# Handovers between the mixers, the routers and the experts: z of the convolution in halves, W's first piece split one stage earlier, row turns placed ahead of warm-ups, the last table places written in the experts' block

**Profile.** The page is one execution under the profiler, slowest core; times in us unless marked ns, Lnnn a source line. Parts: engine busy times, 40 slices in busy tenths (PEclk is TensorE's granted clock), DMA queues, the critical chain, the costliest instruction groups (busy, mean ns, idle before and its releaser), DMA issues. The chain is left out here.

```text
span 1914.3 us, 29515 instructions
## 1 busy us (share of the span) xinstructions
PE 1761.6 (92%) x11404; PEld 1418.1 (74%) x11404; DVE 1195.4 (62%) x1776; ACT 906.8 (47%) x1143; POOL 329.0 (17%) x267
## 2 busy tenths in 40 slices
PE   8999999878999999799999959999999979999990
PEld 6888888856667787588887747888877758888770
DVE  3324544477666455698988864454544459898884
ACT  5212342434434422488888743131221148888870
POOL 0000000021000011344443200000001124444320
PEclk9999999989999999899999969999999979999995
DMA  5433333811000343799999782121234289999977
GB/s 199 152 124 127 113 110 115 177 35 55 2 2 2 123 173 141 297 357 374 375 374 372 301 280 74 33 66 33 77 108 177 99 344 351 384 385 372 366 281 273
DMA packets 145840, 373.36 MB, mean 195 GB/s; under 512 B 41014, under 2 KB 75966, under 8 KB 120974
## 3 DMA queue, kind: packets, MB, share of 16 engines
q1 hardware_dynamic: 114134, 308.34, 44.0%
q0 software_dynamic: 22368, 45.47, 6.7%
q10 hardware_dynamic: 9216, 17.93, 2.5%
HBM read 330.11 MB, written 75.10 MB: 212 GB/s over the span
## 5 line engine op out<-in xcount | busy, mean ns | idle before, releaser
L1516 PE MATMUL ex_ps_h<-even_split 128*128 128x512 f32 x768 | 194.7, 403 | 7.6 <-DVE even_split L1646 7.5
L1516 PE MATMUL ex_ps_h<-odd_split 128*128 128x512 f32 x768 | 194.5, 403 | 7.1 <-DVE odd_split L1646 7.1
L1516 PEld LDWEIGHTS ex_ps_h<-even_split 128*128 128x128 f32 x768 | 142.1, 191 | 44.4 <-DVE even_split L1646 11.0
L1516 PEld LDWEIGHTS ex_ps_h<-odd_split 128*128 128x128 f32 x768 | 142.5, 191 | 43.5 <-DVE odd_split L1646 9.7
L586 PE MATMUL in_ps<-in_w_hi,in_xT_hi 128*128 128x512 f32 (+1 forms) x440 | 170.3, 387 | 0.4 <-DVE in_xT_lo L464 0.2
L586 PE MATMUL in_ps<-in_w_lo,in_xT_hi 128*128 128x512 f32 (+1 forms) x440 | 167.0, 379 | 0.0
L586 PE MATMUL in_ps<-in_w_hi,in_xT_lo 128*128 128x512 f32 (+1 forms) x440 | 165.4, 376 | 0.0
L1925 PE MATMUL conv_ps<-conv_xT_hi,conv_w_hi 128*128 128x512 f32 x384 | 152.0, 396 | 3.1 <-DVE conv_w_lo L1851 3.1
L1925 PE MATMUL conv_ps<-conv_xT_lo,conv_w_hi 128*128 128x512 f32 x384 | 151.1, 394 | 0.0
L1925 PE MATMUL conv_ps<-conv_xT_hi,conv_w_lo 128*128 128x512 f32 x384 | 151.0, 393 | 0.0
L473 DVE TENSOR_SCALAR in_stage<-in_ps,in_rstd 128x512 f32<-128x512 f32 (+1 forms) x56 | 40.0, 715 | 156.5 <-PE in_ps L586 156.5
(11 more groups left out here) (384 smaller groups left out, 4011.2 us busy)
## 6 DMA issues: line engine op xcount, KB each, us to landing
all_region<-in_moe_w_gate SPq DMA_DIRECT2D x16, 1024.0 KB, 9.9
all_region<-in_moe_w_up SPq DMA_DIRECT2D x16, 1024.0 KB, 18.7
all_region<-in_moe_w_down SPq DMA_DIRECT2D x16, 1024.0 KB, 13.8
experts_w_gu<-in_moe_w_gate SPq DMA_DIRECT2D x16, 1024.0 KB, 9.9
experts_w_gu<-in_moe_w_up SPq DMA_DIRECT2D x16, 1024.0 KB, 20.8
experts_w_d<-in_moe_w_down SPq DMA_DIRECT2D x16, 1024.0 KB, 16.2
slot_rows<-slots SPq DMA_DIRECT2D x32, 512.0 KB, 7.2
all_region<-in_ev_w_in SPq DMA_DIRECT2D x12, 1024.0 KB, 6.5
```

The lines of the kernel that those rows point to most:

```text
L1516: last = pe.matmul(ps_h[:, u % 2, :], a[:, u % 2, k, :], w[:, k, :], start=(k == 0 and j == 0), stop=(k == KT - 1 and j == 2))
```

**Starting point.**

- median of 3 runs: 1922.55 us (1921.46 to 1923.53)
- the profiled execution: 1915.91 us, span 1914.3 us
- TensorE busy: 1761.6 us (92%)
- VectorE, ScalarE, GpSimd busy: 62%, 47%, 17%
- mean traffic with HBM over the span: 212 GB/s
- 900 to 1000 us, experts of layer 0: TensorE busy 100.00 us, DMA share 0.96 to 0.97
- 1550 to 1914 us, experts of layer 1 and the end: TensorE busy 310.62 of 364 us, DMA share 0.88
- 1535 to 1540 us, end of the second router: TensorE busy 0.74 us of 5, granted clock 0.50

**Reference program.**

```python
def odd_mixer(xn, w_in, conv_w, conv_b, w_out):
    gate_b, gate_c, h = jnp.split(xn @ w_in, 3, axis=-1)
    u = gate_c * h
    y = conv(u, conv_w) + conv_b          # causal, depthwise, width 3
    return (gate_b * y) @ w_out           # z = gate_b * y

def reference(...):
    h = x
    for layer in range(DEPTH):
        xn = rms_norm(h, mix_norm_g[layer])
        h = h + (even_mixer(xn, ...) if layer % 2 == 0 else odd_mixer(xn, ...))
        xn = rms_norm(h, ffn_norm_g[layer])
        h = h + hierarchical_moe(xn, ...)  # top-1 of 4 groups, top-2 of its 8 experts:
    return h                               # (silu(x @ w_gate) * (x @ w_up)) @ w_down
```

**Change tried.** In the convolution, the last chunk's z is made and split in two halves of 512 columns, each as its product ends, and the first piece of W is split in the same block, into a place that the first two of the convolution's weights have left; its weights are now three tensors instead of one. W's second column block is requested at the end of that block, and TensorE ends it with eight warm-ups. The route block of layer 1 begins without warm-ups. For the first tile, the matmuls on the high part of a piece of W come first and those on the low part behind them. In layer 0 the route block begins with 7 warm-ups, then the turning of the first rows (the attended part first, then the retained part, whose load it waits for), then 8 warm-ups, where it had 24 warm-ups and then the turning. VectorE takes the router's constants behind the first residual addition. At the block's end: 5 warm-ups instead of 8, the last tile's places are written to the table from a lasting buffer in the experts' block, the low part of expert 0's second piece is made there too, and in layer 1 only expert 1's weights are requested ahead (`begun=2`). Two small buffers are placed so that the others begin at multiples of 128 bytes.

```diff
     def projection(self):
-        half = 2 * KT * COLS
-        return [self.all[:, j * half:(j + 1) * half].rearrange("p (b k n) -> p b k n", b=2, k=KT) for j in range(2)]
+        piece = KT // 2 * COLS
+        return [[self.part(at * piece, KT // 2, COLS) for at in places] for places in ((6, 0, 1, 2), (7, 3, 4, 5))]
...
+    def place_first_piece(self, m):
+        with m.nc.sbuf_tensor("first_piece", [P, 2, KT // 2, COLS], F32R, side="right") as piece:
+            pass
+        self.piece_0 = [piece[:, q, :, :] for q in range(2)]
...
+    def last_to_table(self, pool):
+        for c in range(2):
+            pool.indirect_dma_start(
+                out=self.rows_of_table, out_offset=bass.IndirectOffsetOnAxis(ap=self.last_dest[:, c:c + 1], axis=0),
+                in_=self.last_codes[:, c, :], in_offset=None).then_inc(self.listed, 16)
...
-                else:
-                    ahead.load(sp, 1)
...
                 sp.wait_ge(multiplied, CB * NT)
-                for e in (1, 2):
+                for e in range(1, data.begun):
...
+                pool.wait_ge(dest_ready, NT)
                 pool.wait_ge(lists.ready, 1)
                 for e in range(2):
                     lists.gather(pool, e, data.xg[e], last_token)
-                to_table(NT - 1)
...
-                dve.wait_ge(consts_loaded, 16 * 6)
-                dve.wait_ge(places_ready, 1)
-
-                dve.tensor_tensor(wr[:], wr[:], gains_T[:].unsqueeze(2).to_broadcast([P, KT, NL]), ALU.mult).then_inc(wr_ready, 1)
                 for t in range(NT):
+                    if t == 0 and rows is not None:
+                        rest_of_rows(1)
                     add_residual(t, 0)
                     if t:
                         norm(t - 1)
-                    if rows is not None and t + 1 < NT:
+                    if rows is not None and 0 < t < NT - 1:
                         rest_of_rows(t + 1)
+                    if t == 0:
+                        dve.wait_ge(consts_loaded, 16 * 6)
+                        dve.wait_ge(places_ready, 1)
+                        dve.tensor_tensor(wr[:], wr[:], gains_T[:].unsqueeze(2).to_broadcast([P, KT, NL]), ALU.mult
+                                          ).then_inc(wr_ready, 1)
...
-                for piece in range(2):
-                    hi, lo = data.parts[piece]
-                    dve.wait_ge(data.piece_hi[piece], 1)
-                    dve.tensor_tensor(lo, data.raw(piece, 0), hi.bitcast(F32), ALU.subtract).then_inc(data.piece_lo[piece], 1)
+                hi, lo = data.parts[0]
+                dve.wait_ge(data.piece_hi[0], 1)
+                dve.tensor_tensor(lo, data.raw(0, 0), hi.bitcast(F32), ALU.subtract).then_inc(data.piece_lo[0], 1)
...
+                    if t == 0:
+                        pe.wait_ge(w_high, p + 1)
+                        for k in ks:
+                            for j, a in enumerate((hi, lo)):
+                                pe.matmul(ps_o[:, t % 2, cols], a[:, k, :], w_hi[p][:, k % HALF, :],
+                                          start=(k == 0 and j == 0), stop=False)
+                        pe.wait_ge(w_low, p + 1)
+                        for k in ks:
+                            last = pe.matmul(ps_o[:, t % 2, cols], hi[:, k, :], w_lo[p][:, k % HALF, :],
+                                             start=False, stop=(k == KT - 1))
...
                 if rows is not None:
-                    warm_up(pe, ps_o[:, 1, 0:P], cst.ident[:], cst.ident[:], 24)
+                    warm_up(pe, ps_o[:, 1, 0:P], cst.ident[:], cst.ident[:], 7)
                     turn_rows(0)
-                else:
-                    warm_up(pe, ps_o[:, 1, 0:COLS], xT_hi[:, 0, 0:P], xT_hi[:, 0, 0:COLS], 12)
+                    warm_up(pe, ps_o[:, 1, 0:P], cst.ident[:], cst.ident[:], 8)
...
-                warm_up(pe, ps_o[:, 0, 0:COLS], cst.ident[:], hT[:, (NT - 2) % 2, 0:COLS // P, :].rearrange("p k n -> p (k n)"), 8)
+                warm_up(pe, ps_o[:, 0, 0:COLS], cst.ident[:], hT[:, (NT - 2) % 2, 0:COLS // P, :].rearrange("p k n -> p (k n)"), 5)
...
-                for u in range(data.lent, B):
+                for u in range(data.begun, B):
                     if u == data.lent:
                         sp.wait_ge(gathered[1], 16)
...
+        w_01 = m.sb("w_01", [P, 2, 2, KT, P], F32R, side="right")
+        w_2 = m.sb("w_2", [P, 2, KT, P], F32R)
+        w_hi, w_lo = [[w_01[:, q, 0, :, :], w_01[:, q, 1, :, :], w_2[:, q, :, :]] for q in range(2)]
+        first_hi, first_lo = ahead.piece_0
+        first_raw = ahead.raw[0][:, 0:KT // 2, :]
...
                 ahead.load(sp, 0)
+                for j in range(3):
+                    sp.wait_ge(lo_ready[j], KT)
+                ahead.load(sp, 1)
...
+                def finish_chunks():                      # VectorE; ScalarE has its counterpart
+                    dve.wait_ge(ahead.high, 1)
+                    dve.tensor_tensor(first_lo, first_raw, first_hi.bitcast(F32), ALU.subtract).then_inc(ahead.low, 1)
+                    dve.wait_ge(z_hi, KT - 1)
+                    for half in range(2):
+                        at = slice(half * COLS, (half + 1) * COLS)
+                        dve.wait_ge(*((half_product, KT) if half == 0 else (product[2], KT)))
+                        dve.tensor_tensor(z_sb[:, at], y_sb[:, at], ps[:, 2, at], ALU.mult).then_inc(z_ready, 1)
+                        dve.wait_ge(z_hi, KT + half)
+                        dve.tensor_tensor(zT_lo[:, KT - 1, at], z_sb[:, at], zT_hi[:, KT - 1, at].bitcast(F32), ALU.subtract
+                                          ).then_inc(z_lo, 1)
...
+                pe.wait_ge(r_ready, 1)
+                warm_up(pe, ps_r[:, 0:COLS], xT_hi[:, 0, 0:P], xT_hi[:, 0, 0:COLS], 8)
...
+            last_places = top.sb("last_places", [P, 24], I32, side="right")
             cst = Constants(top)
             gates = top.sb("gates", [P, 2 * NT])
             most = top.sb("most", [P, 1], I32)
+            mix_gains_T = top.sb("mix_gains_T", [P, KT])
```

More of the change, by code:

```diff
@@ L190, in __init__ @@
         self.loaded = m.sems("first_loaded", 4)
+        self.high, self.low = m.sem("first_high"), m.sem("first_low")
+    def place_first_piece(self, m):
+        with m.nc.sbuf_tensor("first_piece", [P, 2, KT // 2, COLS], F32R, side="right") as piece:
+            pass
+        self.piece_0 = [piece[:, q, :, :] for q in range(2)]
     def load(self, sp, b):
@@ L689, in raw, with lend @@
         return self.down[buffer] if piece == 2 else self.gu[buffer][:, :, piece * (KT // 2):(piece + 1) * (KT // 2), :]
-    def lend(self, gates, downs, rows=None):
+    def lend(self, gates, downs, rows=None, begun=3):
         self.gu += gates
         self.down += downs
+        self.begun = begun
         self.lent_rows = rows
@@ L719, with __init__ @@
 class Lists:
-    def __init__(self, m, table, xn_dram):
+    def __init__(self, m, table, xn_dram, last_places):
         self.idx = m.sb("idx", [P, NE, 2], I32)
@@ L725, in __init__ @@
         self.gathered = m.sems("gathered", EXPERT_BUFFERS)
-        self.table = table.rearrange("(s e) c -> s e c", e=NE)
+        self.rows_of_table, self.table = table, table.rearrange("(s e) c -> s e c", e=NE)
+        self.last_codes = last_places[:, 0:4].rearrange("p (c n) -> p c n", c=2)
+        self.last_dest = last_places[:, 4:6]
         self.xn_dram = xn_dram
@@ L756, in project_and_route @@
         w_hi, w_lo = data.split.projection()
+        if rows is None:
+            w_hi[0], w_lo[0] = ahead.piece_0
         h = m.sb("h", [P, RS, D])
@@ L791, in project_and_route @@
         raw_loaded = ahead.loaded
-        w_high, w_low, consts_loaded = m.sem("w_high"), m.sem("w_low"), m.sem("consts_loaded")
+        w_high, w_low, consts_loaded = ahead.high, ahead.low, m.sem("consts_loaded")
         res_loaded, h_stored, xn_stored = m.sems("res_loaded", RS), m.sems("h_stored", RS), m.sems("xn_stored", 2)
@@ L932, in _ @@
                 else:
-                    for p in range(2 * CB):
+                    for p in range(1, 2 * CB):
                         high(p)
@@ L1055, in _ @@
                 dve.memset(eps[:], EPS).then_inc(eps_ready, 1)
-                low(0)
                 if rows is not None:
+                    low(0)
                     rest_of_rows(0)
@@ L1111, in multiply @@
                         pe.wait_ge(h_ready, 2 * (t - 2) + b + 1)
-                    cols = slice(b * COLS, (b + 1) * COLS)
-                    if t == 0:
-                        pe.wait_ge(w_low, 2 * b + half + 1)
+                    cols, p = slice(b * COLS, (b + 1) * COLS), 2 * b + half
                     if rows is not None:
@@ L1119, in multiply @@
                         hi, lo = xT_hi[:, :, t * P:(t + 1) * P], xT_lo[:, :, t * P:(t + 1) * P]
[L1120 to L1123, removed]
+                    ks = range(half * HALF, (half + 1) * HALF)
+                    if t == 0:
[8 more added lines that the diff above has]
```

(49 more changed lines are left out.)

32 lines of the change are left out of this document (18 added, 14 removed).

**Predicted.** TensorE was taken as the limit nearly everywhere, so time at four handovers counts: 4.5 + 3.4 + 6 = 13.9 us, discounted to 12.5 for busy DMA engines. Predicted 1910 us, between 1903 and 1917.5, with chance 0.89 for faster.

**Outcome.** Change in run time: -1.1%.

| | before | changed |
|---|---|---|
| median, us | 1922.01 (1916.65 to 1923.53, 4 runs) | 1897.28 (1894.68 to 1906.18, 4 runs) |
| ratio of the two | | 0.9892 (95% interval 0.9868 to 0.9916), 16 to 25 us less, 20.8 by the ratio |
| profiled execution, span | 1914.3 us | 1894.8 us |

A forecast was written before the change was run, and what follows sets the result against it.

The forecast's parts named there:

- The placement: Placement of buffers at multiples of 128 bytes: nothing certain was expected of it.
- The entry into layer 1's route: Handover from convolution to layer 1's route: earlier barrier and ready first piece of W; 4.5 us taken.
- the barrier's 1.4 us: Into layer 1's route: with z in halves the barrier comes about 1.4 us earlier.
- the 0.9 us of the issues taken out ahead of them: Into layer 1's route: the router's constants lose one load ahead of them, 0.9 us.
- the 6.7: Into layer 1's route: useful matmuls could start near 1412.2 instead of 1418.86, 6.7 us earlier.
- The entry into layer 0's route: Layer 0's route: turning after 7 warm-ups instead of 24 brings the rows' first low part near 642.8, 3.4 us.
- The two ends: End of each layer's route: three fewer warm-ups, GpSimd's table writes leave the block; 3 us each, 6 in all.
- held back 0.4 us an end for the gathered rows: Routes' ends: 3 us taken of the warm-ups' 3.4, as gathered rows must land before the turning.
- the forecast's remark that they would crowd the rows: Layer 1's route end: expert 2's weights, no longer requested ahead, no longer crowd the gathered rows.
- The discount of 1.4 us: Experts, DMA engines over 95% busy in long stretches: the summed gain of 13.9 us is discounted to 12.5.
- The feared slower outcome: Layer 1's experts bound by weight stream: expert 2's deferred 3 MB cost about 8 us, giving about 1928; slower had chance 0.04.

**Why the kernel became 21 us faster, and why the prediction fell short.**

The main cause is the handovers at both ends of the two routes, the blocks between mixer and experts. They became 16.1 us shorter in the profiles: layer 0's route went from 146.3 to 140.3 us, and the stretch from the convolution's last product to the experts' first turning of gathered rows from 142.9 to 132.7 us. With the placement of before put back and the handovers left as changed, those stretches stayed at 140.2 and 132.6 us and the kernel was still 13.5 us (9 to 17) faster than before, although its convolution had become slower (231.1 ns a matmul instead of 226.8). The second cause is the placement of the buffers: put alone into the kernel before, it took 6.3 us (3 to 10) off. 16.1 and some 4 to 6 make the measured 20.8 us (16 to 25).

Point by point, against a forecast of 12.5 us (4.5 into layer 1's route, 3.4 into layer 0's, 6 at the two routes' ends, less 1.4 for busy DMA engines, and nothing for the placement at multiples of 128 bytes):

- **The placement was priced at nothing, with no reason given. This step failed.** Before, buffers that began 96 bytes past a multiple of 128 fed the same runs of matmuls as buffers at a multiple. With all at a multiple, the first stage's 512-column matmuls came 227.4 ns apart instead of 231.4. Over the stage's 1,152 of them 4.0 ns are 4.6 us by product; the stage became 4.1 us shorter in the profile (353.3 to 349.2 us). The experts' second product sped up by 4.3 ns, 1.7 us a layer over its 384 matmuls by product, but the experts' stages became only 0.4 us shorter each (325.5 to 325.1 and 361.7 to 361.3 us). The sign was in the profile before: at a granted clock of 1.00, matmuls of one shape came 226.8 ns apart in the convolution, whose operands all lay at multiples, and 231.4 ns apart in the first projection, whose operands did not. I never compared the pace of equal matmuls between stages. Such a difference is a sign and not yet a proof: the experts' first product stayed at 230.2 ns with all its operands at multiples. The Trainium skill, page "SBUF — State Buffer", section "Operand start alignment", says of its rule on start addresses "This is about legality, not speed". The traces here show that between legal addresses there is a difference in speed too, of 4 ns in 227. The page "TensorE: Matmul & The Clock Gate" of the Trainium skill, section "Wait — 56ns, not 53.3ns?", gives 215.7 ns from start to start for 512 columns at 2.4 GHz. No run here reached it: the fastest stretch had 226.2 ns.

- **The entry into layer 1's route was mis-sized. This step failed in its size: 4.5 us forecast, 7.9 measured** at the turning of the first rows (24.0 to 16.2 us behind the last product). The mechanism was the right one: an earlier barrier, a first piece ready behind it (the first useful matmul came 6.7 us earlier, as forecast), and the router's constants as the next limit. Of the constants I counted only the barrier's 1.4 us and the 0.9 us of the issues taken out ahead of them (2.3 together, which the forecast gave as 2.4), and put 4.5 between that and the 6.7. In the trace the issue of the router's expert weights shrank from 5.78 to 1.47 us, and the constants came 12.6 instead of 18.4 us after SyncE's first issue. The 2 MB load of W's second block had not only stood in front of them but had slowed that issue behind it; by what mechanism, no run here shows. With that one load put back at the start of the route, the same issue took 6.86 us, TensorE waited 4.42 us for the first rows, and the kernel took 5.8 us more than the changed one (by their ratios to the kernel before, whose intervals overlap slightly). With z whole and the first piece split late, but the load early, it took 7.3 us more by the same measure. Against the kernel before, the first turning then gained 1.3 and 0.8 us. So neither part gives the gain alone. The chain before had two limits of nearly the same length, the split weights and the constants (TensorE waited only 0.71 us for the second once past the first), and each hid what removing the other would bring.

- **The entry into layer 0's route was right:** 3.4 us forecast, 3.3 measured (8.93 to 5.59 us from the first warm-up to the first product). The time at which the first rows' low part was ready set it, as forecast; the load of the retained rows held the turning up by 0.32 us.

- **The two ends were nearly right, by two errors against each other:** 6 us forecast, 5.0 measured, what the routes gained beyond their entries (2.6 us in layer 0, 2.4 in layer 1). Three warm-ups fewer at each end were counted at half clock, 3.4 us; they came off the part at full clock and gave 2.7 us (9.29 to 6.63 in layer 1), and that is nearly the whole gain. The forecast held back 0.4 us an end for the gathered rows, which were not the limit: the first turning stands behind the barrier alone, as it did before, in layer 1 8.6 us from the first warm-up where it had been 11.2. With expert 2's weights requested ahead again it waited 2.94 us for the gathered rows and came 1.5 us later, as the forecast's remark that they would crowd the rows would have it, with no difference in the kernel's time that could be told.

- **The discount of 1.4 us, for experts whose DMA engines are over 95% busy in long stretches, was wrong as a loss of what the handovers gained.** The experts' stages kept their lengths to 0.4 us each while they started up to 19 us earlier: nothing was given back. What did not show there was most of the 1.7 us a layer of the faster second product; what held the experts back was not isolated. The feared slower outcome, 3 MB behind the barrier costing about 8 us, did not come. Expert 3's first load was issued 1.0 us behind the experts' first turning in the changed kernel (1534.55 and 1533.51) and 3.0 us behind it before (1555.57 and 1552.62).

Together the terms that were missed, some 4 to 6 us of placement, 3.4 at layer 1's entry and 1.4 of discount, less 1.0 at the ends, are what lies between the forecast of 12.5 us and the 20.8 measured.

What stays open is the rule behind the placement. A run whose operands were all 96 bytes off was as fast as one with all at a multiple (the experts' first product, 230.0 and 230.2 ns). Shifting only the stationary operand of the experts' second product slowed it to 233.6 ns, and shifting only the moving one had it at 233.5. In the first stage with mixed offsets, the matmuls whose own two operands agreed were slow too. Why they are slower was not isolated; offsets other than 0 and 96 were not tried.

**What to carry to other kernels.**

Compare the pace of equal matmuls between stages at full clock: a few nanoseconds of difference over a thousand of them is microseconds, and between the first projection and the convolution it came here from buffers that began at different offsets within 128 bytes. At a handover, list every chain that ends at the next wait with its end time; where two end within a microsecond of each other, changing one alone gives little (here about 1 us), and both together much more (here 7.9). Request large loads one stage early also for the sake of what is issued behind them: here a small load in many short pieces took 1.4 to 1.8 us to issue behind 2 MB of residual rows and gains, and 5.8 to 6.9 us with 2 MB of W ahead of those. Before pricing warm-ups that go, look at the granted clock of each part of them: the last ones may be those at full clock.

**What the runs showed of the hardware that was not expected.**

- Start offsets of SBUF operands change TensorE's rate: 884 against 867 float32 matmuls of 512 columns in 200 us without idle time, with a stationary weight buffer moved to 96 bytes past a multiple of 128 while the moving one stayed at a multiple.
- The issue of one small DMA with many short pieces (128 KB) held SyncE for 1.39 to 1.77 us in the five profiles without W's 2 MB requested ahead in that block, and for 5.78, 5.89 and 6.86 us in the three with it; 2 MB of residual rows and gains stood ahead of it in all eight. The gain vector behind it took 3.3 to 3.9 us to issue without that load ahead and 3.5 to 3.7 with it, so the slowing fell on the first of the two.
- A row of eight equal warm-ups did not run at one pace: TensorE's granted clock was 0.50 from 1541.5 to 1545.7 us and 1.00 from 1545.9 to 1550.7.
